# A hybrid encoder layer: the memory's keys and values as three products of split operands

### Which function is being tuned?

```python
def memory_cross_attention(x, mem, wq, wk, wv, wo):      # x (1, 512, 1024), mem (1, 256, 1024), wk, wv (1024, 512)
    q = (x @ wq).reshape(B, S, MEM_HEADS, MEM_HEAD_DIM)
    k = (mem @ wk).reshape(B, M, MEM_HEADS, MEM_HEAD_DIM)     # marked
    v = (mem @ wv).reshape(B, M, MEM_HEADS, MEM_HEAD_DIM)     # marked
    s = jnp.einsum('bshd,bmhd->bhsm', q, k, preferred_element_type=jnp.float32) * (MEM_HEAD_DIM ** -0.5)
    p = jax.nn.softmax(s, axis=-1).astype(v.dtype)
    o = jnp.einsum('bhsm,bmhd->bshd', p, v).reshape(B, S, MEM_WIDTH)
    return o @ wo

x = layer_norm(DN_ALPHA * x + hybrid_mixer(x, w_in, rpb, conv_w, w_mix_out), ln1_g, ln1_b)
x = layer_norm(DN_ALPHA * x + memory_cross_attention(x, mem, wq, wk, wv, wo), ln2_g, ln2_b)
x = layer_norm(DN_ALPHA * x + expert_choice_moe(x, w_router, w_gate, w_up, w_down), ln3_g, ln3_b)
```

### What was edited?

The weights of the memory's keys and values become pieces 12 to 19 and pass through the two piece buffers; the convolution's pieces become 20 to 31. ScalarE writes the memory's high part `m_hi` in front of piece 12, VectorE the low part `m_lo`. `mem_k` makes a key product of 24 matmuls, `mem_v` takes the value weights in four pieces, with two banks held over all four. Chunks 6 and 7 are loaded when the low parts of the pieces before in their slots are written. Where a line is not listed, it is as before.

```diff
-FILL = [[PJ_MK, PJ_MK + 1], [PJ_MK + 2, PJ_MK + 3], [PJ_MV], [PJ_MV + 1]] + [[n] for n in range(PJ_C, PJ_OUT)]
+FILL = [[PJ_MK, PJ_MK + 1], [PJ_MK + 2, PJ_MK + 3], [], [PJ_MV, PJ_MV + 1]] + [[n] for n in range(PJ_C, PJ_OUT)]
-PIECES = 24
+PIECES = 32
+V_PIECES, MK_PIECES, MV_PIECES, CONV_PIECES = range(8, 12), range(12, 16), range(16, 20), range(20, 32)
...
+        m_lo, m_hi = parts("m_lo", ring, 6 * SLOT, KT, M), parts("m_hi", ring, 6 * SLOT + KT * M, KT, M)
...  SyncE
-            sp.wait_ge(projected, PJ_MV)
-            load_pre(6)
-            sp.wait_ge(projected, PJ_C)
-            load_pre(7)
-            for c, done in ((CH_OUT, 15), (CH_OUT + 1, 19)):
+            for c, done in ((6, 15), (7, 19), (CH_OUT, 23), (CH_OUT + 1, 27)):
...  ScalarE
             split(10)
             split(11)
+            act.wait_ge(mem_in, 16)
+            for a in range(2):
+                k = slice(4 * a, 4 * a + 4)
+                nc.scalar.activation(m_hi[:, k, :], memT[:, k, :], ACT.Copy).then_inc(mem_hi_split, 1)
+            split(12)
+            split(13)
             act.wait_ge(v_used, 4)
...  ScalarE, in unit u
-                if 4 <= u < NU - 2:
-                    split(10 + u)
+                if 2 <= u < NU - 2:
+                    split(18 + u if u >= 4 else 14 + 2 * u)
+                if u in (2, 3):
+                    split(15 + 2 * u)
                 for n in FILL[u]:
                     if n < PJ_MV:
+                        split(n + 14 - PJ_MK)
                         keep_proj(n, kmT[:, n - PJ_MK, :], M)
...
-                if u in (1, 2):
-                    split(11 + u)
...  TensorE
+            def mem_k(p):
+                n = PIECE_PJ[p]
+                acc, hi, lo = pj[n % 2][:, 0:M], piece[:, p % 2, 0], piece[:, p % 2, 1]
+                pe.wait_ge(proj_kept[n % 2], n // 2)
+                pe.wait_ge(mem_lo_split, 2)
+                pe.wait_ge(hi_split, p)
+                for k in range(KT):
+                    nc.tensor.matmul(acc, hi[:, k, :], m_hi[:, k, :], start=k == 0, stop=False)
+                for k in range(KT):
+                    nc.tensor.matmul(acc, hi[:, k, :], m_lo[:, k, :], start=False, stop=False)
+                pe.wait_ge(lo_split, p)
+                for k in range(KT):
+                    mm = nc.tensor.matmul(acc, lo[:, k, :], m_hi[:, k, :], start=False, stop=k == KT - 1)
+                mm.then_inc(projected, 1)
+
+            def mem_v(p):
...
+                pe.wait_ge(hi_split, p)
+                for j in range(2):
+                    for t in range(MT):
+                        for m in (m_hi, m_lo):
+                            nc.tensor.matmul(acc[t], m[:, k0 + j, P * t:P * t + P], hi[:, j, :],
+                                             start=k0 + j == 0 and m is m_hi, stop=False)
+                pe.wait_ge(lo_split, p)
+                last = p == MV_PIECES[-1]
+                for j in range(2):
+                    for t in range(MT):
+                        mm = nc.tensor.matmul(acc[t], m_hi[:, k0 + j, P * t:P * t + P], lo[:, j, :], start=False,
+                                              stop=last and j == 1)
+                        if last and j == 1:
+                            mm.then_inc(projected, 1)
+                if not last:
+                    mm.then_inc(mem_v_used, 1)
...
             for u in range(NU):
                 na_scores(u)
-                for n in FILL[u]:
-                    filler(n)
+                if u in (2, 3):
+                    for p in MV_PIECES[2 * u - 4:2 * u - 2]:
+                        mem_v(p)
+                else:
+                    for n in FILL[u]:
+                        filler(n)
...  VectorE
+            for a in range(2):
+                k = slice(4 * a, 4 * a + 4)
+                dve.wait_ge(mem_hi_split, a + 1)
+                nc.vector.tensor_tensor(m_lo[:, k, :], memT[:, k, :], m_hi[:, k, :].bitcast(F32), ALU.subtract)\
+                    .then_inc(mem_lo_split, 1)
             dve.wait_ge(v_used, 4)
```

More of the change, by code:

```diff
@@ L63 @@
 MU = 8
-FILL = [[PJ_MK, PJ_MK + 1], [PJ_MK + 2, PJ_MK + 3], [PJ_MV], [PJ_MV + 1]] + [[n] for n in range(PJ_C, PJ_OUT)]
+FILL = [[PJ_MK, PJ_MK + 1], [PJ_MK + 2, PJ_MK + 3], [], [PJ_MV, PJ_MV + 1]] + [[n] for n in range(PJ_C, PJ_OUT)]
 CH_MK, CH_MV, CH_OUT, CH_MQ, CH_MO = 3, 4, 8, 10, 11
 PRE_SLOT = (0, 1, 7, 0, 1, 7, 0, 1, 7, 0, 3, 5)
-PIECES = 24
-PIECE_CHUNK = [c for c in (0, 1, 2, 5, 6, 7) for _ in range(4)]
-V_PIECES = range(8, 12)
-PIECE_PJ = list(range(8)) + [None for _ in V_PIECES] + list(range(PJ_C, PJ_OUT))
+PIECES = 32
+PIECE_CHUNK = [c for c in range(8) for _ in range(4)]
+V_PIECES, MK_PIECES, MV_PIECES, CONV_PIECES = range(8, 12), range(12, 16), range(16, 20), range(20, 32)
+PIECE_PJ = list(range(8)) + [None for _ in V_PIECES] + list(range(PJ_MK, PJ_MV)) + [None for _ in MV_PIECES] \
+    + list(range(PJ_C, PJ_OUT))
 OUT_K = (4, 6, 0, 2)
@@ L229, in build @@
         stored = sem("stored")
+        mem_v_used, mem_hi_split, mem_lo_split = sem("mem_v_used"), sem("mem_hi_split"), sem("mem_lo_split")
         def pre_flat(c):
@@ L253, in piece_used @@
                 eng.wait_ge(v_used, p - V_PIECES[0] + 1)
+            elif p == MV_PIECES[-1]:
+                eng.wait_ge(projected, PJ_C)
+            elif p in MV_PIECES:
+                eng.wait_ge(mem_v_used, p - MV_PIECES[0] + 1)
             else:
@@ L649, in turn @@
                 mm.then_inc(turned, 1)
[L651 to L657, removed]
             def from_x(p):
@@ L728, in filler @@
                 if n >= PJ_C:
-                    from_x(12 + n - PJ_C)
+                    from_x(CONV_PIECES[n - PJ_C])
                 elif n < PJ_MV:
[L731 to L740, removed]
+                    mem_k(MK_PIECES[n - PJ_MK])
@@ new lines, in mem_v @@
+            def mem_v(p):
+                hi, lo = (piece[:, p % 2, h].rearrange("p k n -> p (k n)").rearrange("p (k n) -> p k n", k=2)
+                          for h in range(2))
+                k0 = 2 * (p - MV_PIECES[0])
+                acc = [pj[(PJ_MV + t) % 2][:, :] for t in range(MT)]
+                if k0 == 0:
+                    for t in range(MT):
+                        pe.wait_ge(proj_kept[(PJ_MV + t) % 2], (PJ_MV + t) // 2)
+                pe.wait_ge(hi_split, p)
[7 more added lines that the diff above has]
+                for j in range(2):
+                    for t in range(MT):
+                        mm = nc.tensor.matmul(acc[t], m_hi[:, k0 + j, P * t:P * t + P], lo[:, j, :], start=False,
[4 more added lines that the diff above has]
+                    mm.then_inc(mem_v_used, 1)
@@ L1332, in dense_chunks @@
     blocks = [w_in[:, 512 * n:512 * n + 512] for n in range(6)]
-    chunks = [pieces(blocks[0]), pieces(blocks[1]), by_row(blocks[2]), by_row(w_k), by_row(w_v), pieces(blocks[4]),
+    chunks = [pieces(blocks[0]), pieces(blocks[1]), by_row(blocks[2]), pieces(w_k), by_row(w_v), pieces(blocks[4]),
               pieces(blocks[5]), pieces(blocks[3]), by_row(w_out[:, 0:512]), by_row(w_out[:, 512:1024]), by_row(w_q),
```

### What did one profiled run look like?

How to read it: one execution, slowest core, us unless ns; L and a number is a source line. 1 busy time by engine, 2 the same in 40 slices (tenths; PEclk the granted TensorE clock), 3 DMA queues, 4 the chain that set the end, 5 groups by cost and what they waited for, 6 DMA issues and landing times.

```text
span 1292.4 us, 13555 instructions
## 1 busy us (share of the span) xinstructions
PE 1152.6 (89%) x5620; PEld 576.8 (45%) x5620; DVE 264.4 (20%) x465; ACT 191.4 (15%) x352; POOL 124.5 (10%) x61
## 2 busy tenths in 40 slices
PE   8999998989499999999889978997998899789874
PEld 6876777888453343333224322422432243234221
DVE  2012377637610020020002002000200020020005
ACT  4223434142100000000000001000000100010003
POOL 4412225321003000000000000000000000000003
PEclk9999999999699999999999999999999999999997
DMA  9432222163769999999999999999999999999992
GB/s 370 160 117 88 99 75 112 69 254 166 293 235 427 426 424 428 429 428 426 429 429 430 426 428 429 430 427 427 429 429 427 427 429 430 427 427 428 430 425 97
DMA packets 38030, 442.19 MB, mean 342 GB/s; under 512 B 6512, under 2 KB 6640, under 8 KB 10736
## 3 DMA queue, kind: packets, MB, share of 16 engines
q1 hardware_dynamic: 34512, 438.55, 81.0%
q10 hardware_dynamic: 3488, 3.22, 0.8%
HBM read 439.65 MB, written 2.10 MB: 342 GB/s over the span
## 4 chain that ended last, share of the span: by engine, by line
PE 72%; DMA 17%; DVE 6%; ACT 3%; issue 1%; POOL 1%; SPq 0%; POOLq 0%; ACTq 0%; DVEq 0%
PE bank L970 25%; DMA ring<-in_w_exp 16%; PE bank L992 16%; PE bank L929 5%; PE bank L1002 4%; PE bank L667 2%; PE bank L669 2%; PE bank L672 2%; PE bank L656 2%; ACT yt L618 1%; PE bank L979 1%; PE bank L804 1%; PE bank L805 1%; PE bank L806 1%; PE bank L648 1%
## 5 line engine op out<-in xcount | busy, mean ns | idle before, releaser
L970 PE MATMUL bank<-ring,yt 128*64 128x512 f32 x2048 | 452.7, 595 | 43.8 <-DMA ring<-in_w_exp 43.8
L970 PEld LDWEIGHTS bank<-ring,yt 128*64 128x64 f32 x2048 | 142.9, 137 | 336.0 <-issue 256.4
L992 PE MATMUL bank<-ring,yt 128*64 128x512 f32 x992 | 221.0, 595 | 29.4 <-ACT yt L618 22.6
L992 PEld LDWEIGHTS bank<-ring,yt 128*64 128x64 f32 x992 | 72.2, 137 | 158.4 <-issue 121.4
L1250 DVE TENSOR_TENSOR work<-bank,work 128x512 f32<-128x512 f32 x32 | 22.1, 692 | 445.6 <-PE bank L970 445.6
L615 ACT ACTIVATE work<-bank 128x512 f32<-128x512 f32 x32 | 19.1, 598 | 551.2 <-PE bank L970 551.2
L405 POOL TENSOR_SCALAR stat<-stat 128x1 f32<-128x1 f32 x3 | 1.7, 555 | 866.7 <-ACT work L633 866.7
L1256 DVE TENSOR_TENSOR xT<-bank,xT 128x512 f32<-128x512 f32 x64 | 44.3, 692 | 165.3 <-PE bank L1002 165.3
L929 PE MATMUL bank<-yt,res 128*128 128x128 f32 x512 | 63.3, 283 | 13.3 <-DVE yt L1236 13.3
L929 PEld LDWEIGHTS bank<-yt,res 128*128 128x128 f32 x512 | 60.3, 197 | 25.6 <-DVE xT L1256 17.7
L398 POOL TENSOR_TENSOR piece<-ring,piece 128x1024 fp32r<-128x1024 f32 x23 | 55.8, 2427 | 121.7 <-ACT piece L458 121.7
(11 more groups left out here) (164 smaller groups left out, 998.8 us busy)
## 6 DMA issues: line engine op xcount, KB each, us to landing
ring<-in_w_exp SPq DMA_DIRECT2D x182, 2048.0 KB, 30.3
ring<-in_dense SPq DMA_DIRECT2D x11, 2048.0 KB, 8.4
ring<-in_w_exp SPq DMA_DIRECT2D x16, 1024.0 KB, 32.9
ring<-in_x_turned SPq DMA_DIRECT2D x8, 256.0 KB, 5.6
res<-in_na_bias SPq DMA_DIRECT2D x1, 2048.0 KB, 24.3
res<-in_x SPq DMA_DIRECT2D x1, 2048.0 KB, 7.8
xT<-in_w_exp SPq DMA_DIRECT2D x1, 2048.0 KB, 9.2
out<-xT SPq DMA_DIRECT2D x4, 512.0 KB, 2.6
```

The costliest lines, as they stand in the source:

```text
L970: mm = nc.tensor.matmul(bank[2 * g + n % 2][64 * c:64 * c + 64, :], xeT[:, kk, 64 * e:64 * e + 64], exp_rhs(j, first, k, c), start=kk == 0 ...
L992: mm = nc.tensor.matmul(bank[5][64 * n:64 * n + 64, :], hidT[:, s, 64 * c:64 * c + 64], exp_rhs(j, first, s, n), start=(g, c, s) == (0, 0, ...
```

### What were the times without the change?

| | |
|---|---|
| median of three runs | 1295.26 us (1293.75 to 1296.32) |
| the profiled execution: its own time, its span | 1294.17 us, 1292.4 us |
| TensorE busy over the span | 1152.6 us (89%) |
| VectorE, ScalarE, GpSimd busy over the span | 264.4, 191.4, 124.5 us |
| 75.5 to 109.8 us: TensorE, VectorE, ScalarE, GpSimd busy | 34.3, 8.0, 12.1, 4.7 us |
| 395 to 1292 us (experts): TensorE busy, share of the DMA engines | 789.5 us of 897, 0.98 |
| chain that ended last, by engine | PE 72%, DMA 17%, VectorE 6%, ScalarE 3% |

### What happened to the run time?

Change in run time: -0.37%.

| | before | after |
|---|---|---|
| median of six runs | 1295.28 us (1293.75 to 1296.32) | 1290.68 us (1288.43 to 1291.35) |
| ratio, 95% interval | | 0.9963 [0.9953, 0.9973] |
| the profiled execution: its own time, its span | 1294.17 us, 1292.4 us | 1288.43 us, 1286.4 us |
| first key product to the projection of unit 4 | 75.89 to 110.33 us: 34.44 us | 75.72 to 105.11 us: 29.39 us |
| TensorE, GpSimd busy over the span | 1152.6, 124.5 us | 1148.7, 142.7 us |

The change makes the kernel 4.6 us faster, 3.5 to 6.1 us by the interval. The profiled execution is the fastest of the six, so its span overstates the gain a little.

What follows compares the result with a forecast made beforehand. TensorE alone was taken to bound the stretch to unit 4: 28.3 us of plain products become 22.4, less perhaps 0.2 us of delay, a gain of 5.7. Thus 1295.3 - 5.7 = 1289.6 us, range 1287.3 to 1292.2.

Steps and rivals of the forecast that it cites:

- TensorE sets the end of the stretch: From first key product to unit 4's projection, 75.89 to 110.33 us, waits run through TensorE alone; other engines hide behind it.
- The price of the split products: Memory's keys 11.5 us and values 10.9 us as three split products, 22.4 us in all, 5.9 us less than plain.
- The pieces' passage hides behind TensorE: Eight pieces through two buffers: GpSimd's 2.4 us each fits under a TensorE product of 2.7 to 2.9 us.
- The next projection held back by perhaps 0.2 us: At unit 4, ScalarE splits the eighth and following piece before keeping the value products, delaying the projection perhaps 0.2 us.
- The memory's own split is hidden: Splitting the memory into high and low parts runs while TensorE is still on the earlier values; no size given.
- The lead reaches the end: Gain of 5.7 us at unit 4 moves later loads and the experts' stage earlier; nearly all reaches the end.
- The strongest way to the other side: If the two piece buffers don't overlap, eight pieces take 35.4 us instead of 28.3, time 1302 us; slower given 0.05.

### Why was the prediction right, and which term was mis-sized?

The main cause of the measured gain is TensorE's own price: the memory's four key and two value products cost 23.28 us as three split products each, against 28.32 us as plain float32 ones, in a stretch (from the first key product to the projection of unit 4) in which TensorE is never idle for a piece. With all splits, loads and orders of the change kept and only the products made plain again, the kernel took 1295.61 us, a ratio of 1.0007 [0.9998, 1.0016] to the kernel before: 4.93 us more than the changed kernel, and the gain was gone.

The forecast was 1289.6 us, with 1287.3 to 1292.2 as the range; it measured 1290.68. Point by point:

- **TensorE sets the end of the stretch.** This held. The time between the products stayed at 6.11 us (6.12 before), TensorE waited for no piece, and with the product of the two low parts added as a fourth the stretch grew by 7.48 us, where the count of matmuls gives 7.5.
- **The price of the split products, forecast as 22.4 us.** This was the term that was mis-sized: it measured 23.28, 0.9 us more. The forecast took the steady prices, 0.12 us a matmul of 256 columns and 1.81 us for eight of 512. The first eight split matmuls after a unit's plain products cost more: 1.14 and 1.15 us instead of 0.96 for the keys, 2.04 and 2.07 instead of 1.81 for the values. The four of them make 0.19 + 0.18 + 0.23 + 0.26 = 0.86 us. The price was to be read in the chain of waits of the kernel before, where the first pass of unit 4's projection took 2.04 us and the pass behind it 1.81:

```profile
110.33 2.04 PE bank L667 x8
112.37 1.81 PE bank L669 x8
```

The forecast had this first pass among its rows, cut off by their window: seven matmuls in the 1.81 us that eight take elsewhere. So the stretch gave 5.05 us, not 5.7.

- **The pieces' passage hides behind TensorE.** This held. GpSimd's 2.4 us a piece were done 1.8 to 2.8 us before TensorE needed them from piece 13 on. With each low part written twice GpSimd became the pace, and the stretch went from 29.4 to 37.4 us: the room is there, but it is less than another 2.4 us a piece.
- **The next projection held back by perhaps 0.2 us.** This was about 0.1 us. Its weight load waits 0.21 us for ScalarE to keep the value products; in the chain this shows as 0.01 us of issue and a first pass of 2.12 us in place of 2.04. The splits in front of that keeping are those of the convolution's first two pieces (100.80 and 103.52 us), and not, as the forecast had it, of the memory's last piece and the one behind it.
- **The memory's own split is hidden.** This held: the low part was written at 70.05 us, and TensorE first read it at 76.69.
- **The lead reaches the end.** This held within what can be resolved. The kernel after was ahead by 5.22 us at the projection of unit 4 and by 5.2 us at the first expert product; the medians differ by 4.6 us, with 3.5 to 6.1 as the interval. The profiled execution gained 0.8 us more among the experts. From the first expert product to the end of the span, the six profiles of this study took 928.5 to 929.7 us, in no order of the changes to the stretch, so these 0.8 us are not put down to the change.

The strongest way to the other side, the two buffers not overlapping (1302 us), did not come about; it would have shown GpSimd in the chain, as the kernel with each low part written twice does.

The Trainium skill, page "FP8 and Floating Point Precision", section "TensorE Precision Notes", says that true FP32 takes four passes through the array: high by high, high by low, low by high and low by low. The traces here agree nearly: a plain product of 256 columns costs 444 ns (7.10 us for 16 products, two records each), 3.7 times the 120 ns of a split one. By four equal passes three of them would cost 21.2 us, an estimate from that page; it measured 23.28, since a split matmul costs a little more than a quarter of a plain one and the first ones after plain work more again.

### What carries over to other kernels?

Where TensorE alone fills a stretch, replacing plain float32 products by three split ones saved 18% of the products' time here (28.3 to 23.3 us), 16% at 256 columns and 19% at 512; with the product of the two low parts as a fourth the kernel took 1298.22 us, 3.2 us more than the kernel before beside it (1295.02 us). Count the first matmuls after a change from plain to split products apart, at the price that the trace shows just there. Before new operands go through a double buffer, compare the slowest engine's time for a piece with the product it hides under: 2.4 us of GpSimd under 2.7 to 2.9 us of TensorE left TensorE busy, 4.8 us did not.

### What did the runs show of the hardware?

The first split matmuls behind plain ones are slower: 1.14 us for eight of 256 columns after a unit's plain products, 0.96 us after other split ones, in the same unit and at a granted clock of 1.00. This is not tied to plain work alone. In the kernel with each low part written twice, eight split matmuls came behind other split ones after 0.56 us of idle time, and the timeline gives them 1.22 us against 1.12 for eight that follow at once:

```profile
80.94 1.12 PE L751 MATMUL bank<-m_lo,piece 128*128 128x256 f32 x8
82.62 1.22 PE L754 MATMUL bank<-m_hi,piece 128*128 128x256 f32 x8 [0.56 <-POOL piece L407]
```

In the changed kernel's timeline the eights behind plain work take 1.21 and 1.22 us, too. (The chain counts from the end of the work before, so its 1.14 and 0.96 us are not these lengths.) The runs show the price, not what causes it.

In the same kernel with the low parts written twice TensorE was idle for 1.76 us up to 92.37 us. It then worked without a pause, but its granted clock was 0.50 (1.2 GHz) from 93.0 to 96.0 us and 1.00 (2.4 GHz) again from 96.4 us on. After another wait of 1.77 us, up to 111.63 us, it stayed at 1.00.

VectorE's subtraction for the memory's low part, two of one shape (ns min/median/max, first and last start us):

```profile
L1101 DVE TENSOR_TENSOR m_lo<-ring,m_hi x2: 1215/1899/2583, 66.3 to 68.8; 128x1024 fp32r<-128x1024 f32 x2
```

The first overlapped GpSimd's own subtraction (65.43 to 67.83 us) for 1.5 us and took 2.58 us; the second, behind it, took 1.22 us. The Trainium skill, page "GPSIMD Engine Reference", section "8. Key points", says that GpSimd shares its SBUF interfaces with VectorE, with contention where an instruction of VectorE has two SBUF inputs; this row agrees. Here it cost nothing, as both ended over 6 us before TensorE read the result.
